# Five stores of zeros to the scratch rows, moved from the seventh round of stage A to behind its last modulation loads

## The chip, the cores and the metric

The kernel runs on one core of a Trainium2 chip. The metric is the device time of one execution in microseconds. The engines are TensorE (PE in the profile, its weight loads PEld), VectorE (DVE), ScalarE (ACT), GpSimd (POOL) and SyncE (SP). SP computes nothing: it issues nearly all DMAs, one after the other, and waits in that order.

## What is computed

One inference step of a hybrid layer in float32, for 256 prompt rows and 64 sample rows with a cache of 256 rows (model width 1024). Cut to what matters here:

```python
mod = silu(c) @ w_ada + b_ada          # shift1, scale1, gate1, shift2, scale2, gate2
h = rmsnorm(x) * (1 + scale1) + shift1
proj = h @ w_in                        # A: q|k|v, B: q|k|v, gate_A, gate_B
A = differential attention, 8 heads; B = stick-breaking attention, 16 heads
mix = sigmoid(gate_A) * (A @ w_oa) + sigmoid(gate_B) * (B @ w_ob)
x = x + gate1 * (mix @ w_out)
h2 = rmsnorm(x) * (1 + scale2) + shift2
x = x + gate2 * moe(h2)                # 1 of 4 groups, then 2 of its 8 experts
```

The expert stage writes each weighted expert row to a scratch tensor in memory, `expert_rows` (`y_dram`, 641 rows of 1024 floats: one row for what is dropped and two for each of the 320 tokens), and reads both rows of a token back. The five stores of zeros write rows 1 to 640 beforehand.

## The kernel before, in words

The kernel is a string of stages: the first modulation columns and the norm, stage A (differential attention), mixing A, stage B (stick-breaking attention), mixing B, the output product, the router, and the experts.

Stage A goes through eight heads in a software pipeline of eleven iterations, h = 0 to 10. Weights come as blocks of three times 128 columns (`raw`, two buffers, 1.5 MB); ACT rounds a block into `w_hi`, DVE takes the rest into `w_lo`, and TensorE multiplies with both parts (`mm3`, L635 to L637). In iteration h TensorE projects head h, transposes the queries and keys of head h - 1 (L811, L815), transposes the attention maps of the head before (L828) and multiplies with the values of head h - 3 (L640), whose result it transposes at L793. ACT copies projected rows into `stage[h % 2]`: at L1296 the sample rows (`stage_out(2, 0)`), for which it waits for `a_proj`, and for `a_stored`, `a_qkT` and `a_vkept` of head h - 2, since these read the same buffer. GpSimd applies the rotary embedding to `stage` (L2096 to L2110) and then releases `a_roped`. Beside all that, every iteration from h = 3 multiplies two blocks of the modulation weights (`ada_late`, two buffers of 1 MB, `ada_round`), the last one at h = 10.

At the end of stage A, mixing A begins: gate and `w_oa` blocks of 256 columns (1 MB each) go through the same `raw` buffers. Their first pair is loaded within SP's last two rounds, the second pair by the first pass of `mix_loads`. In the last iteration, h = 10, ACT does `split(0, ...)` of the second gate block (L1258) before anything else of the iteration, the squares of the last head's output (L1315) among it.

SP's order is written out by hand. In its rounds of stage A it issues, for head h: the weight load of head h + 2 (`a_weights`, L367; in the last two rounds the first mixing blocks, L389), when `split_done` and `a_proj` say that the buffer is free; `a_store(h - 1, ...)`, four stores of new keys and values from `stage` (L398 and L400), when `a_roped` says they are ready; the two cache loads; and the two modulation loads `load_late(h - 1, n)` (L377), each when `late_used` says that its buffer has been multiplied. The seventh round is h = 6, the eighth h = 7. Behind them come `a_store(7, 1)` and `load_late(7, n)`, and then `mix_loads` for the second gate block and the second `w_oa` block. The zero stores (L438) count on `late_moves`, for which SP waits in stage B (L491, 80), and TensorE, DVE and GpSimd behind the attention stages (144).

Of the kernel before, what the change touches and what calls it, by code (L numbers as in the profile page):

```python
# [7 lines left out]
P = 128  # L8
D = 1024
KD = D // P  # L10
SEQ, DEC, PAST = 256, 64, 256
TOK = SEQ + DEC
# [71 lines left out]
def build(nc, t_in, t_out):  # L84
    g = t_in
    ctx = ExitStack()
    with ctx:
        def sem(name):
            return ctx.enter_context(nc.semaphore(name))
# [5 lines left out]
        def place(name, shape, dt, at):  # L95
            assert at + 4 * int(np.prod(shape[1:])) <= end, name
            return nc.alloc_sbuf_tensor_at(name, shape, dt, offset=at)
# [83 lines left out]
        zero_rows = place("zero_rows", [P, D // 4], F32, (end - D) // 32 * 32)  # L181
# [101 lines left out]
        y_dram = nc.dram_tensor("expert_rows", [1 + 2 * TOK, D], F32).ap()  # L283
# [3 lines left out]
        setup_done = sem("setup_done")  # L287
# [73 lines left out]
        def _(sp):  # L361
# [11 lines left out]
            def load_late(h, n):  # L373

                if not (isinstance(h, int) and h == 0):
                    sp.wait_ge(late_used, 2 * h + n - 1)
                sp.dma_start(ada_late[n][:], w_ada3[:, :, bass.ds((8 + 2 * h + n) * ADA_COLS, ADA_COLS)]).then_inc(late_in[n], 16)  # L377
# [51 lines left out]
            with sp.Fori(1, 3) as i:  # L429
                for j in range(2):  # L430
# [2 lines left out]
                    a_cache_load(2 * i + j, j, False)  # L433
                    for n in range(2):
                        load_late(2 * i + j - 1, n)
            sp.wait_ge(setup_done, 3)
            for n in range(2 * TOK // P):
                sp.dma_start(y_dram[1 + n * P:1 + (n + 1) * P].rearrange("p (b n) -> p b n", b=4),  # L438
                             zero_rows[:].unsqueeze(1).broadcast_to([P, 4, D // 4])).then_inc(late_moves, 16)
            for j in range(2):  # L440
                sp.wait_ge(split_done, S_A + 7 + j)
                sp.wait_ge(a_proj, 3 * (6 + j) + 1)
# [5 lines left out]
            a_store(7, 1)  # L448
            for n in range(2):
                load_late(7, n)  # L450

            def mix_loads(gate_col, prj, s0, c):
                for j in range(2):
                    units = sp.to_reg(s0 + 2 * c - 1 + j)
                    sp.wait_ge(small_in, 16)
                    sp.wait_ge(split_done, units)
                    load_prj(j, prj if j else w_in3[:, :, gate_col:gate_col + D], c)
# [1794 lines left out]
```

## Time and profile before

| | us |
|---|---|
| median of 3 runs | 792.23 (790.97 to 793.19) |
| the profiled execution, its own time | 793.83 |
| its span, first to last instruction | 791.8 |
| TensorE busy | 704.6 (89%) |
| VectorE, ScalarE, GpSimd busy | 357.9, 269.2, 89.9 |
| bytes moved | 201.93 MB, mean 255 GB/s |

A row of a timeline gives the start in us from the span's start, the duration, the engine, the line of the kernel, the operation with what it writes and reads, and a count; in brackets stands the idle time of the engine just before it, and who ended that. SPq is SP's time for issuing a DMA, not the transfer's. The busy share is a mean over stages with different limits, so what counts is read from the rows around a change.

### The profile page before, as it was taken

To read this page: it belongs to the slowest core of one execution; us is meant where nothing else is said; L and a number is where in the kernel's file an instruction comes from. 1 tells how busy PE (TensorE), PEld (TensorE's weight loads), DVE (VectorE), ACT (ScalarE), POOL (GpSimd) and SP (SyncE) were. 2 spreads that over 40 slices of the span, in tenths; PEclk is the share of its full clock that TensorE was granted. 3 is DMA by queue.
4 is the path that set the end of the run, shared out by engine and by line. 5 is a ranking of instruction groups with operands and counts; after the bars stand their busy time and mean duration, and the time that the engine had idled before them with its cause. 6 is when DMAs were issued, how large, how long until landed. Compare 5 with 4: busy or idle time off the path is not lost.

```text
span 791.8 us, 13931 instructions
## 1 busy us (share of the span) xinstructions
PE 704.6 (89%) x5347; PEld 563.1 (71%) x5347; DVE 357.9 (45%) x570; ACT 269.2 (34%) x499; POOL 89.9 (11%) x151
## 2 busy tenths in 40 slices
PE   0699999998699999999997999968899999887786
PEld 0288789887599999999996999956555565554442
DVE  0475777766424343333433536562333423223138
ACT  0444665644344434445543343220111110101100
POOL 2002322222000001111111000012012121211100
PEclk9989999999989999999998999987999999999999
DMA  9959478794633976551314545798999999999993
GB/s 311 364 128 272 148 227 242 247 314 137 214 107 118 241 208 188 140 141 49 106 52 123 153 166 182 297 363 326 420 415 417 417 416 418 416 420 417 418 343 121
DMA packets 134217, 201.93 MB, mean 255 GB/s; under 512 B 11641, under 2 KB 115977, under 8 KB 121112
## 3 DMA queue, kind: packets, MB, share of 16 engines
q1 hardware_dynamic: 127096, 191.21, 68.7%
q0 software_dynamic: 5184, 8.20, 2.9%
q10 hardware_dynamic: 1888, 1.86, 0.8%
q8 instruction: 32, 0.52, 0.3%
q14 instruction: 17, 0.14, 0.1%
HBM read 193.80 MB, written 18.12 MB: 268 GB/s over the span
## 4 chain that ended last, share of the span: by engine, by line
PE 44%; issue 16%; SPq 13%; DVE 8%; ACT 7%; DMA 5%; DVEq 2%; ACTq 2%; POOL 2%; POOLq 1%
PE ps L640 22%; SPq L529 8%; PE ps L635 6%; PE ps L637 6%; PE ps L636 6%; SPq L539 4%; DMA e_w<-in_w 4%; ACT w_hi L1258 3%; DVE w_lo L1593 2%; DMA raw<-in_w_in 1%; SPq L438 1%; ACT sig_r L1392 1%; ACT z_na L1439 1%; DVEq L1841 1%; ACTq L1391 1%
## 5 line engine op out<-in xcount | busy, mean ns | idle before, releaser
L640 PE MATMUL ps<-e_w,xgT 128*64 128x256 f32 x1024 | 118.9, 390 | 10.9 <-DMA e_w<-in_w 6.7
L640 PEld LDWEIGHTS ps<-e_w,xgT 128*64 128x64 f32 x1024 | 78.7, 141 | 47.5 <-issue 16.8
L635 PE MATMUL ps<-hT_hi,w_hi 128*128 128x320 f32 x320 | 102.3, 320 | 3.0 <-DVE w_lo L1593 2.7
L1593 DVE TENSOR_TENSOR w_lo<-raw,w_hi 128x2048 fp32r<-128x2048 f32 (+1 forms) x26 | 68.1, 2619 | 76.3 <-ACT w_hi L1258 76.3
L637 PE MATMUL ps<-hT_hi,w_lo 128*128 128x320 f32 x320 | 99.6, 311 | 0.0
L636 PE MATMUL ps<-hT_lo,w_hi 128*128 128x320 f32 x320 | 99.5, 311 | 0.0
L1258 ACT ACTIVATE w_hi<-raw 128x2048 fp32r<-128x2048 f32 (+1 forms) x26 | 56.4, 2169 | 29.0 <-PE ps L637 25.8
L635 PEld LDWEIGHTS ps<-hT_hi,w_hi 128*128 128x128 f32 x320 | 60.8, 190 | 5.4 <-issue 4.1
L1961 DVE TENSOR_SCALAR h_e<-h_e 128x256 f32<-128x256 f32 x16 | 4.7, 295 | 129.5 <-ACT h_e L1507 129.5
L640 PE MATMUL ps<-e_w,hidT 128*64 128x512 f32 x256 | 58.5, 598 | 4.2 <-issue 3.4
L636 PEld LDWEIGHTS ps<-hT_lo,w_hi 128*128 128x128 f32 x320 | 60.7, 190 | 0.0
L637 PEld LDWEIGHTS ps<-hT_hi,w_lo 128*128 128x128 f32 x320 | 60.7, 190 | 0.0
L1507 ACT ACTIVATE h_e<-ps 128x256 f32<-128x256 f32 x16 | 6.1, 383 | 133.5 <-PE ps L640 133.5
L635 PE MATMUL ps<-w_hi,hT_hi 128*128 128x384 f32 x128 | 45.6, 356 | 0.0
L637 PE MATMUL ps<-w_hi,hT_lo 128*128 128x384 f32 x128 | 43.7, 341 | 0.0
L636 PE MATMUL ps<-w_lo,hT_hi 128*128 128x384 f32 x128 | 43.5, 340 | 0.0
L640 PEld LDWEIGHTS ps<-e_w,hidT 128*64 128x64 f32 x256 | 17.8, 136 | 34.4 <-issue 33.1
L635 PE MATMUL ps<-oT_hi,w_hi 128*128 128x320 f32 x128 | 40.6, 317 | 1.1 <-DVE oT_lo L1799 1.1
L636 PE MATMUL ps<-oT_lo,w_hi 128*128 128x320 f32 x128 | 40.2, 314 | 0.0
L637 PE MATMUL ps<-oT_hi,w_lo 128*128 128x320 f32 x128 | 40.1, 313 | 0.0
L1603 DVE TENSOR_TENSOR w_lo<-raw,w_hi 128x1536 fp32r<-128x1536 f32 (+1 forms) x20 | 33.5, 1697 | 9.9 <-ACT w_hi L1265 9.9
L2206 POOL DMA_INDIRECT expert_rows<-y_sb,idx x14 | 14.1, 1005 | 168.8 <-DVE y_sb L1974 161.4
(276 smaller groups left out, 1282.2 us busy)
## 6 DMA issues: line engine op xcount, KB each, us to landing
e_w<-in_w SPq DMA_DIRECT2D x94, 1024.0 KB, 23.7
raw<-in_w_in SPq DMA_DIRECT2D x45, 512.0 KB
ada_late<-in_w_ada SPq DMA_DIRECT2D x16, 1024.0 KB, 6.4
ada_first<-in_w_ada SPq DMA_DIRECT2D x8, 1024.0 KB, 22.0
raw<-in_w_in SPq DMA_DIRECT2D x8, 1024.0 KB
raw<-in_w_oa SPq DMA_DIRECT2D x4, 1024.0 KB
raw<-in_w_ob SPq DMA_DIRECT2D x4, 1024.0 KB
raw<-in_w_out SPq DMA_DIRECT2D x4, 1024.0 KB
```

The source lines that it names most:

```text
L438: sp.dma_start(y_dram[1 + n * P:1 + (n + 1) * P].rearrange("p (b n) -> p b n", b=4), zero_rows[:].unsqueeze(1).broadcast_to([P, 4, D // 4] ...
L529: sp.dma_start(ew[2 * q + half][w][:, ks, :], g[name].rearrange("e (p k) f -> e p k f", k=KD)[2 * p + half][:, ks, :]).then_inc(w3_late if ...
L539: sp.dma_start(ew[2 * q + half][2][:], g["w2"].rearrange("e (p m) d -> e p m d", m=2)[2 * p + half]).then_inc(w2_in[q], 16)
L635: nc.tensor.matmul(out, lhs_hi, rhs_hi, start=first, stop=False, skip_group_check=True)
L636: nc.tensor.matmul(out, lhs_hi, rhs_lo, start=False, stop=False, skip_group_check=True)
L637: return nc.tensor.matmul(out, lhs_lo, rhs_hi, start=False, stop=last, skip_group_check=True)
L640: return nc.tensor.matmul(out, lhs, rhs, start=first, stop=last, skip_group_check=True)
L1258: A(w_hi[j][:, :, 0:width], raw[j][:, :, 0:width], ACT.Copy).then_inc(split_hi, 1)
L1391: act.drain()
L1593: V.tensor_tensor(w_lo[j][:, :, 0:width], raw[j][:, :, 0:width], f32(w_hi[j][:, :, 0:width]), ALU.subtract).then_inc(split_done, 1)
L1603: last = V.tensor_tensor(w_lo[j][:, ks, 0:width], raw[j][:, ks, 0:width], f32(w_hi[j][:, ks, 0:width]), ALU.subtract)
L2206: G.indirect_dma_start(y_dram, bass.IndirectOffsetOnAxis(ap=idx[:, 1, p:p + 1], axis=0), y_sb[j][:], None, bounds_check=2 * TOK, oob_is_er ...
```

## The change

The five stores and the wait ahead of them move from before SP's seventh round of stage A to behind its last two modulation loads, and thus directly ahead of `mix_loads`. Each store writes 128 rows, 512 KB, from one row block of zeros in the on-chip memory, in pieces of 1 KB.

```diff
--- before.py
+++ after.py
@@ -433,10 +433,6 @@
                     a_cache_load(2 * i + j, j, False)
                     for n in range(2):
                         load_late(2 * i + j - 1, n)
-            sp.wait_ge(setup_done, 3)
-            for n in range(2 * TOK // P):
-                sp.dma_start(y_dram[1 + n * P:1 + (n + 1) * P].rearrange("p (b n) -> p b n", b=4),
-                             zero_rows[:].unsqueeze(1).broadcast_to([P, 4, D // 4])).then_inc(late_moves, 16)
             for j in range(2):
                 sp.wait_ge(split_done, S_A + 7 + j)
                 sp.wait_ge(a_proj, 3 * (6 + j) + 1)
@@ -448,6 +444,10 @@
             a_store(7, 1)
             for n in range(2):
                 load_late(7, n)
+            sp.wait_ge(setup_done, 3)
+            for n in range(2 * TOK // P):
+                sp.dma_start(y_dram[1 + n * P:1 + (n + 1) * P].rearrange("p (b n) -> p b n", b=4),
+                             zero_rows[:].unsqueeze(1).broadcast_to([P, 4, D // 4])).then_inc(late_moves, 16)
 
             def mix_loads(gate_col, prj, s0, c):
                 for j in range(2):
```

## Rows read from the trace of the kernel before

**Rows 1.** The page: the chain that ended last, shares of the span by line.
```profile
PE ps L640 22%; SPq L529 8%; PE ps L635 6%; PE ps L637 6%; PE ps L636 6%; SPq L539 4%; DMA e_w<-in_w 4%; ACT w_hi L1258 3%; DVE w_lo L1593 2%; DMA raw<-in_w_in 1%; SPq L438 1%; ACT sig_r L1392 1%; ACT z_na L1439 1%; DVEq L1841 1%; ACTq L1391 1%
```

**Rows 2.** Timeline of SP's DMA issues, then of GpSimd: start, duration, operation, count, idle before.
```profile
146.74 1.01 SPq L377 DMA_DIRECT2D ada_late<-in_w_ada  x2
147.97 7.24 SPq L438 DMA_DIRECT2D expert_rows<-zero_rows  x5
155.31 1.90 SPq L389 DMA_DIRECT2D raw<-in_w_in  x1
157.26 2.55 SPq L398 DMA_DIRECT2D out_a_k_prompt<-stage  x1
...
161.02 0.60 SPq L400 DMA_DIRECT2D out_a_v_sample<-stage  x1
...
151.65 0.60 POOL L2110 TENSOR_TENSOR stage<-rope_x,rope_y 128x192 f32<-128x192 f32 x1
```

**Rows 3.** Timelines of ACT and DVE in the steady rounds and the next.
```profile
126.34 0.66 ACT L1296 ACTIVATE stage<-ps 64x192 f32<-64x192 f32 x2
...
144.50 0.66 ACT L1296 ACTIVATE stage<-ps 64x192 f32<-64x192 f32 x2
...
166.62 0.66 ACT L1296 ACTIVATE stage<-ps 64x192 f32<-64x192 f32 x2 [3.83 <-issue]
...
138.18 1.75 DVE L1603 TENSOR_TENSOR w_lo<-raw,w_hi 128x1536 fp32r<-128x1536 f32 x1
```

**Rows 4.** Timeline of TensorE in the same rounds.
```profile
156.89 0.82 PE L828 MATMUL ps<-cst,amap 128*128 128x128 f32 x6
...
158.49 2.82 PE L640 MATMUL ps<-raw,xnT 128*64 128x192 f32 x32
...
173.47 0.65 PE L811 MATMUL ps<-cst,stage 128*128 128x128 f32 x4 [1.05 <-POOL stage L2110]
...
178.87 0.83 PE L828 MATMUL ps<-cst,amap 128*128 128x128 f32 x6
```

**Rows 5.** Windows: length, busy time of each engine, granted clock, DMA share, GB/s.
```profile
core 0: us, PE busy (x) PEld busy (x) DVE busy (x) ACT busy (x) POOL busy (x), PEclk, DMA share, GB/s
150.00:162.00 12.00, 12.00 (x97) 10.85 (x96) 8.08 (x14) 8.22 (x21) 2.51 (x6) 1.00 1.06 366
156.00:158.00 2.00, 2.00 (x18) 1.79 (x19) 2.00 (x2) 0.92 (x3) 0.00 (x0) 1.00 1.09 385
176.00:178.00 2.00, 2.00 (x8) 2.00 (x8) 2.00 (x3) 0.40 (x1) 0.00 (x0) 0.50 0.11 29
```

**Rows 6.** Timeline of SP from the end of stage A.
```profile
201.41 1.01 SPq L377 DMA_DIRECT2D ada_late<-in_w_ada  x2
202.84 1.14 SPq L389 DMA_DIRECT2D raw<-in_w_in  x1
...
284.64 0.43 SPq L489 DMA_DIRECT2D mod_rows<-modT  x1
```

**Rows 7.** Timeline of ACT at the end of stage A.
```profile
208.82 0.53 ACT L1339 ACTIVATE oT_hi<-ps,subln 128x320 fp32r<-128x320 f32 x1 [1.07 <-PE ps L793]
212.61 1.91 ACT L1258 ACTIVATE w_hi<-raw 128x2048 fp32r<-128x2048 f32 x1 [3.27 <-DMA raw<-in_w_in]
...
226.23 1.92 ACT L1258 ACTIVATE w_hi<-raw 128x2048 fp32r<-128x2048 f32 x1 [5.06 <-PE ps L637]
```

**Rows 8.** Timeline of TensorE from the end of stage A.
```profile
210.05 1.96 PE L640 MATMUL ps<-ada_late,c_cols 128*32 128x128 f32 x64
216.73 0.90 PE L793 MATMUL ps<-cst,o_n 128*128 128x128 f32 x3 [4.72 <-DVE o_n L1715]
```

**Rows 9.** Windows around two pauses of TensorE, and one in the mixing stage.
```profile
38.00:46.00 8.00, 6.00 (x35) 4.70 (x36) 7.90 (x28) 2.70 (x5) 0.00 (x0) 0.57 0.69 146
216.00:224.00 8.00, 6.49 (x28) 6.09 (x29) 3.30 (x3) 3.31 (x9) 0.00 (x0) 0.57 0.18 46
230.00:240.00 10.00, 10.00 (x70) 9.95 (x68) 2.42 (x2) 4.46 (x7) 0.00 (x0) 1.00 0.33 105
```

## The prediction

> **What bounds the kernel now.** I read the page first. Its chain of waits is mostly TensorE's products, with several lines of SP in it, L438 of the zero stores (1%) among them [rows 1]. The kernel is a string of stages with different limits, so the change is worth what it does where the stores leave and where they arrive. I then read SP's timeline around both places, the timelines of ScalarE (ACT) and TensorE beside it, and the DMA rates in windows.
>
> In the steady rounds of stage A, ACT's copy of the sample projection into `stage` (L1296) starts at 126.34 and 144.50, a round of 18.16 us [rows 3]. The next round breaks this. SP spends 7.24 us on issuing the five zero stores, the gate load follows at 155.31, and only then come the four stores of `a_store(5, 1)`, issued by 161.62 [rows 2]. These had been ready since 152.25, the end of GpSimd's last rotary addition (151.65 + 0.60) [rows 2]. ACT's next copy, into `stage[1]`, was due at 162.66; it came at 166.62, after an idle 3.83 us put down to "issue", which means that the profile names no engine [rows 3]. In the code this copy waits for `a_proj`, `a_stored[1]`, `a_qkT` and `a_vkept`; the sample projection on TensorE runs from 158.49 for 2.82 us, so it is done at 161.31 [rows 4], and the stores of the stage buffer are what is late. They end on the same saturated DMA queue: 366 GB/s over 150 to 162 us [rows 5].
>
> At the other end of stage A, ACT is the one who waits, and for a load: `split(0, ...)` of the second gate block starts at 212.61 after 3.27 us of idle, put down to the DMA of `raw` [rows 7]. This load was issued at 202.84, right behind the last two modulation loads at 201.41 [rows 6]. Behind ACT's split (1.91 us) are queued the squares of the last output (L1315), and behind them on TensorE the output transposes, which wait 4.72 us and start at 216.73 [rows 7, 8]. So the gate load sets the end of stage A. After it TensorE is busy nearly without gap through the mixing products, 10.00 of 10 us in 230 to 240 [rows 9]. Nothing there takes up a delay, and later stages start on semaphores, with no clock of their own.
>
> **Part by part: what leaves the seventh round.** The stores leave SP's queue ahead of its seventh and eighth rounds: 24 DMAs are now issued before them (in each of two rounds one weight load, four stores, two cache loads, two modulation loads; then four stores and two modulation loads). The weight load of L389 can go at 147.9, 7.3 us earlier; the row of DVE's split shows its gate open since 139.93 (138.18 + 1.75) [rows 3]. The stores of `a_store(5, 1)` then wait for GpSimd alone: 152.25 instead of 157.26. Ahead of them in the queue there are 3.1 MB instead of 5.8 MB from 146.74, at 366 GB/s some 8.6 us, so they land at about 157 to 158, ahead of ACT's need at 162.66. The gain at ACT is 166.62 - 162.66 = 3.96 us. On TensorE I take it where it has passed through: the map transposes (L828) start at 156.89 and 178.87; with the period of 18.16 they would be due at 175.05. So 3.82 us, in which there are waits (1.05 us for GpSimd's rotary addition) and then the low clock that follows, 0.50 in 176 to 178 [rows 4, 5]. From there to 201 the next rounds are a chain of TensorE, DVE and ACT with no DMA as releaser, so all of it moves up by 3.8 us. That is the gain, and only that: the chain of waits puts 7 us of SP's time on the path there, but what comes next after them (ACT ready, TensorE busy) is only 3.8 us earlier.
>
> **What arrives behind the last modulation loads.** The modulation loads wait for TensorE, so they go at 201.41 - 3.82 = 197.6. Behind them SP issues the five stores before it gets to `mix_loads`. Price: by SP's time 7.24 us [rows 2]; by bytes 5 x 524,288 = 2.62 MB, at 366 GB/s [rows 5] 7.2 us. The two agree, and the situation is the same as at 147 us (two modulation loads just ahead), so I take 7.2; bounds are 6.8 us (385 GB/s, the best row [rows 5]) and 8.1 us (323 GB/s: 3.15 MB, the two modulation loads and the gate load, in the 9.74 us from 202.84 to 212.58 [rows 6, 7], a dear end, since the start of the transfers lies in it). The gate load is issued at 202.84 - 3.82 + 7.3 = 206.3 and lands at 212.58 - 3.8 + 7.2 = 216.0. ACT would be ready for it at 209.35 - 3.8 = 205.5 (L1339 ends at 209.35 [rows 7]), so its wait grows from 3.3 to 10.4 us, and all the stores' time shows: the wait for the gate load was there already, and so there is no cover.
>
> A page's price is a little dearer. The Trainium skill (DMA: Bandwidth & Descriptors, "Measured") advises to batch DMAs to at least 1 MiB to get 75% of a peak of 436 GB/s, which for stores of half a MiB, below 327 GB/s then, makes at least 8.0 us, an estimate from that page; by it the sum would be +4.2 instead of +3.4. The trace does not agree: these very stores moved in windows of 366 and 385 GB/s [rows 5].
>
> **What is not touched.** The second mixing load (`w_oa`) stands right behind the gate load, 1.05 MB or 2.9 us at 366 GB/s; ACT takes it only when TensorE has finished with `w_hi[1]`, at 226.23, 13.6 us after the gate load's landing [rows 7], so it keeps some 10 us of cover, and both move alike. The next user of `late_moves` on SP is the wait for 80 behind the issue at 284.64 [rows 6], 70 us after the stores have landed; those for 144 come later still. SP's other work in these two rounds (cache loads, stores, modulation loads) waits on TensorE or GpSimd and not for SP.
>
> The clock: TensorE would stand still from 208.2 to about 220.1 instead of from 212.0 to 216.73. Before, the granted clock is 0.57 over 216 to 224, so the low level (0.50 of full, 1.2 GHz) held for some 6.9 of these 8 us; around the pause near 39 us it is 0.57 over 38 to 46 as well [rows 9], although that pause was another one. A longer pause at the low level costs nothing while nothing runs, and both episodes had the same length, so I put it at 0, with bounds of -0.7 and +0.8 us.
>
> **Sum.** -3.8 + 7.2 = +3.4 us. Against the profiled execution: span 791.8 to 795.2, its time 793.83 to 797.2 (2.0 us lie around the span). That execution is 1.6 us above the median of the runs, 792.23, so the forecast for the median is 792.23 + 3.4 = 795.6 us.
>
> **Rivals.**
> - *The gate load does not stand behind the stores* (faster). For it: stores write to memory and the load reads, on 16 DMA engines; were SP's issue short (0.4 us each where the queue is empty, as the issue of 0.43 us at 284.64 [rows 6]) and the load served beside them, it would land as now, and the 3.8 us stay: 788.4. Against it: at 157 to 166 us the stores behind the zero stores were late, which is the same dependence in the same queue [rows 2, 3]. It decides from the point where the stores hold the load up by less than 1.4 us. The Trainium skill (DMA: Bandwidth & Descriptors, "Queues, rings and completion order") says that completion isn't FIFO per issuing engine, though each DMA engine takes its ring's descriptors in order; its first half is for this rival, its second against. 7%.
> - *Partly held*: SP issues faster, or the load shares the bandwidth and is held up by 2 to 6 us: 790.5 to 794.5, hardly told from no change. 18%.
> - *The gain around 162 us does not come* (slower still): ACT's 3.83 us have another releaser that the profile hides, or the next wait stands at the same place. Then 7.2 us alone: 799.4. For it: the profile names only "issue". Against: all other inputs of that copy were there by 161.3 [rows 3, 4]. 10%.
> - That the change does nothing would need both terms at zero: both rows are waits that the moved instructions stand in, so I see no case for it beyond the second rival.
>
> **How the numbers follow.** My forecast has 65%, with an own range of 794.5 to 797.3 (bounds 6.8 to 8.1 and the clock). The range for 8 in 10 leaves out the first rival and most of the third: 791.5 to 798.0. 0.3% is 2.4 us, about what a measurement of this kernel can tell from no change: faster 0.07; within 0.21 (the second rival and a corner of the forecast); slower 0.72.
>
> **What the changed profile would show.** Around 162: no idle of ACT before L1296, L828 near 175.1, no low clock near 176. SP: five issues of L438 from 198.7 to 206, L389 at 206.3. ACT's split (L1258) near 216.0 with some 10 us of idle put down to the DMA of `raw`; the output transposes near 220.1; from there every row about 3.4 us later than before. Wrong would be: L438 issued in far less than 7 us, a gate load that lands before 214.5, a stall of ACT near 163 that stays, or another stall between 175 and 198.

## The result, and the profile after

The changed kernel took 798.52 us in the median of 7 runs (795.57 to 800.19), the kernel before 791.01 us in 7 runs of its own (787.80 to 793.19). The ratio is 1.0088 with an interval of 1.0063 to 1.0113. A second, longer comparison (the first experiment below) gave 1.0055, 1.0030 to 1.0081. So the change costs some 4 to 7 us, where I forecast 3.4. The median is 0.5 us above the upper end of my range for 8 in 10 (798.0) and 1.2 above that of my own forecast (797.3).

The page of the kernel after, its span and the lines of the chain:

```profile
span 796.7 us, 13931 instructions
...
PE ps L640 24%; SPq L529 8%; PE ps L635 7%; PE ps L637 7%; PE ps L636 7%; SPq L539 4%; DMA e_w<-in_w 4%; ACT w_hi L1258 3%; DVE w_lo L1593 2%; DMA raw<-in_w_in 1%; SPq L449 1%; ACT sig_r L1392 1%; ACT z_na L1439 1%; PE ps L828 1%; DVEq L1841 1%
```

The stores are L449 now and stand in the chain as before. SP's timeline:

```profile
146.07 1.01 SPq L377 DMA_DIRECT2D ada_late<-in_w_ada  x2
147.34 1.12 SPq L389 DMA_DIRECT2D raw<-in_w_in  x1
151.61 0.39 SPq L398 DMA_DIRECT2D out_a_k_prompt<-stage  x1
...
196.91 1.01 SPq L377 DMA_DIRECT2D ada_late<-in_w_ada  x2
197.97 7.52 SPq L449 DMA_DIRECT2D expert_rows<-zero_rows  x5
205.90 1.45 SPq L389 DMA_DIRECT2D raw<-in_w_in  x1
...
226.22 0.39 SPq L389 DMA_DIRECT2D raw<-in_w_in  x1
```

The weight load stands right behind the modulation loads of the seventh round (147.34), and the stores of the head before, which stood behind the zero stores until 161.62 [rows 2], are out from 151.61 on, as soon as GpSimd lets them. At the end of stage A the zero stores take 7.52 us of SP, and the gate load is issued at 205.90. ACT's timeline:

```profile
143.83 0.67 ACT L1296 ACTIVATE stage<-ps 64x192 f32<-64x192 f32 x2
...
162.00 0.66 ACT L1296 ACTIVATE stage<-ps 64x192 f32<-64x192 f32 x2
...
204.42 0.53 ACT L1339 ACTIVATE oT_hi<-ps,subln 128x320 fp32r<-128x320 f32 x1 [1.17 <-PE ps L793]
217.60 1.91 ACT L1258 ACTIVATE w_hi<-raw 128x2048 fp32r<-128x2048 f32 x1 [12.65 <-DMA raw<-in_w_in]
...
231.08 1.92 ACT L1258 ACTIVATE w_hi<-raw 128x2048 fp32r<-128x2048 f32 x1 [4.91 <-PE ps L637]
```

The copy at 162.00 has no idle before it; it came at 166.62 after 3.83 us [rows 3]. The split of the second gate block starts at 217.60 after 12.65 us of idle; that was 212.61 after 3.27 us [rows 7]. TensorE, the map transposes and the output transposes:

```profile
156.21 0.82 PE L828 MATMUL ps<-cst,amap 128*128 128x128 f32 x6
...
174.38 0.82 PE L828 MATMUL ps<-cst,amap 128*128 128x128 f32 x6
...
221.73 0.90 PE L793 MATMUL ps<-cst,o_n 128*128 128x128 f32 x3 [12.64 <-DVE o_n L1715]
```

The map transposes are 18.17 us apart; they were 21.98 [rows 4]. The output transposes wait 12.64 us where they waited 4.72 [rows 8]. This execution was 0.67 us ahead before the change could act (L1296 at 143.83 against 144.50 [rows 3]), so I measure from there: from that copy to the output transposes it takes 72.23 us before (216.73 - 144.50) and 77.90 after (221.73 - 143.83), 5.67 us more. From the output transposes to the end of the span it is 575.1 us before (791.8 - 216.7) and 575.0 after (796.7 - 221.7): nothing later adds or takes back anything above 0.1 us. Of the profiled executions the whole difference is 796.7 - 791.8 = 4.9 us, which is the 5.67 less the 0.67 of the head start and the 0.1 of the rest.

Windows of the kernel after:

```profile
core 0: us, PE busy (x) PEld busy (x) DVE busy (x) ACT busy (x) POOL busy (x), PEclk, DMA share, GB/s
150.00:162.00 12.00, 12.00 (x99) 10.84 (x97) 8.49 (x16) 8.37 (x21) 1.99 (x5) 1.00 0.68 217
176.00:178.00 2.00, 2.00 (x33) 1.88 (x35) 1.47 (x4) 0.16 (x1) 0.00 (x0) 1.00 0.04 8
202.00:204.00 2.00, 0.89 (x8) 0.65 (x7) 1.05 (x3) 1.00 (x3) 0.00 (x0) 1.00 0.95 281
204.00:206.00 2.00, 2.00 (x12) 2.00 (x11) 0.55 (x1) 0.53 (x1) 0.00 (x0) 0.51 1.06 368
206.00:208.00 2.00, 2.00 (x37) 1.74 (x40) 0.00 (x0) 0.00 (x0) 0.00 (x0) 0.64 1.09 385
221.00:229.00 8.00, 6.49 (x29) 6.09 (x30) 3.31 (x3) 3.31 (x9) 0.00 (x0) 0.57 0.17 44
```

In 150 to 162 us the queue is no longer full: 217 GB/s and a share of 0.68, against 366 and 1.06 [rows 5]. At the end of stage A it is full, with one dip to 281 GB/s. The granted clock of 0.51 and 0.64 in 204 to 208 costs nothing here: TensorE is through with its last products at 209.1 and then stands still until 221.73 all the same. After the output transposes the granted clock is 0.57 over 8 us, as it was [rows 9].

### The profile page after: what moved, and what is told of

Read it like the earlier page. It is cut to its first block, busy times and chain, and to the rows that moved or that the text cites. A ratio compares the mean times of both kernels' runs of the same rounds, so it can differ in the third digit from the quotient of the medians.

```text
span 796.7 us, 13931 instructions
## 1 busy us (share of the span) xinstructions
PE 703.6 (88%) x5347; PEld 564.7 (71%) x5347; DVE 358.1 (45%) x570; ACT 269.4 (34%) x499; POOL 89.9 (11%) x151
## 4 chain that ended last, share of the span: by engine, by line
PE 48%; issue 15%; SPq 13%; ACT 7%; DVE 6%; DMA 5%; DVEq 2%; POOL 2%; ACTq 2%; POOLq 1%
PE ps L640 24%; SPq L529 8%; PE ps L635 7%; PE ps L637 7%; PE ps L636 7%; SPq L539 4%; DMA e_w<-in_w 4%; ACT w_hi L1258 3%; DVE w_lo L1593 2%; DMA raw<-in_w_in 1%; SPq L449 1%; ACT sig_r L1392 1%; ACT z_na L1439 1%; PE ps L828 1%; DVEq L1841 1%
```

## Experiments

**The changed kernel again.** No edit.

> The changed kernel unchanged, for a second profile and a narrower ratio. In its first profile 15 of the 16 parts of the gate load have landed at 215.40 us and the last at 217.58, and a fetch of 16 KB of instructions starts at 209.00 on one of the DMA engines. Theory (the stores cost 7.5 us in the queue, and the fetch holds up one of the 16 engines by some 2 us more): again about 9.5 us from modulation loads to gate load beyond the 11.2 of before, of which 2 us for the last part alone. Rival (chance): the last part lands within 0.5 us of the others this time, and the cost is 7.5 us.

Measured: 796.52 us against 791.72, ratio 1.0055 (1.0030 to 1.0081). The modulation loads go at 197.45 and ACT's split starts at 218.27: 20.82 us, 9.6 more than the 11.20 of before (212.61 - 201.41 [rows 6, 7]). From the copy at 144.38 to the output transposes at 222.39 it takes 78.01 us. The trace has a landing time for each of the 16 parts of a transfer. Of those of the gate load, 15 have landed at 215.91 and the last at 218.24. So the 9.5 us came again, and the late last part with it; chance as the rival had it (within 0.5 us of the others) is out.

**The kernel before again.** No edit.

> The kernel before, unchanged, for a second profile and the spread of the comparison. Both theories: ratio 1.000 within 0.3%; ACT idle 3.3 us before the gate block's split, and 3.8 us before its copy at 166 us, if these waits are the kernel's and not one execution's.

Measured: 791.28 us, ratio 0.9996 (0.9975 to 1.0016). ACT idles 3.88 us before its copy at 165.04, and 3.36 us before the split at 211.19, 11.29 us behind the modulation loads. Both waits are the kernel's. From copy to output transposes it takes 72.44 us (215.31 - 142.87).

**The gain alone: stores behind all loads of mixing A.**

```diff
             for n in range(2):
                 load_late(7, n)
-            sp.wait_ge(setup_done, 3)
-            for n in range(2 * TOK // P):
-                sp.dma_start(y_dram[...], zero_rows[...]).then_inc(late_moves, 16)
...
             with sp.Fori(1, 4) as c:
                 mix_loads(6 * D, prj3[0], S_MIXA, c)
+            sp.wait_ge(setup_done, 3)
+            for n in range(2 * TOK // P):
+                sp.dma_start(y_dram[...], zero_rows[...]).then_inc(late_moves, 16)
```

> The stores leave the seventh round and go behind the last loads of mixing A, where the queue is idle (245 to 255 us in the kernel before). Theory (gain of 3.8 us in stage A, loss only because the gate load queues behind the stores): 3.8 us faster than before, 11 to 13 us faster than the changed kernel; ACT waits 3.3 us for the gate load as before. Rival (the gain around 162 us is not carried to the end): within 1 us of before.

Measured: 788.08 us against 791.97, ratio 0.9960 (0.9939 to 0.9980), a gain of 3.2 us by the ratio and 3.9 by the medians. SP at the end of stage A:

```profile
196.83 1.01 SPq L377 DMA_DIRECT2D ada_late<-in_w_ada  x2
198.25 0.97 SPq L389 DMA_DIRECT2D raw<-in_w_in  x1
199.54 2.39 SPq L389 DMA_DIRECT2D raw<-in_w_oa  x1
```

ACT and then TensorE in the same kernel:

```profile
143.77 0.66 ACT L1296 ACTIVATE stage<-ps 64x192 f32<-64x192 f32 x2
...
161.93 0.66 ACT L1296 ACTIVATE stage<-ps 64x192 f32<-64x192 f32 x2
...
207.83 1.91 ACT L1258 ACTIVATE w_hi<-raw 128x2048 fp32r<-128x2048 f32 x1 [3.05 <-DMA raw<-in_w_in]
...
211.95 0.55 PE L793 MATMUL ps<-cst,o_n 128*128 128x128 f32 x3 [4.52 <-DVE o_n L1715]
```

ACT's copy comes 18.16 us after the one before, and its wait for the gate load is 3.05 us, as before the change; the split starts 11.00 us behind the modulation loads. From copy to output transposes it takes 68.18 us, 4.05 less than before. The gain of the forecast is there in full and reaches the end.

**Order or bytes: stores behind the second pair of mixing loads.** Here `mix_loads` for c = 1 stands alone ahead of the stores, and the loop runs over the rest.

```diff
-            # wait and five zero stores
...
-            with sp.Fori(1, 4) as c:
+            mix_loads(6 * D, prj3[0], S_MIXA, 1)
+            # wait and five zero stores
+            with sp.Fori(2, 4) as c:
```

> The stores go directly behind the second gate load and the second w_oa load instead of directly ahead of them. Theory: the order in SP's queue decides, so the gate load lands about 11.2 us after the modulation loads' issue as before, and the kernel is 3.8 us faster than before. Rival (the bytes decide, whatever their order, since the transfers share the DMA engines): ACT waits for the gate load by 3 us or more longer than before, and the kernel is not faster than before.

Measured: 787.85 us against 791.97, ratio 0.9949 (0.9928 to 0.9971). SP, and ACT's split of the gate block:

```profile
197.90 1.01 SPq L377 DMA_DIRECT2D ada_late<-in_w_ada  x2
199.09 1.51 SPq L389 DMA_DIRECT2D raw<-in_w_in  x1
200.76 2.52 SPq L389 DMA_DIRECT2D raw<-in_w_oa  x1
203.32 9.89 SPq L458 DMA_DIRECT2D expert_rows<-zero_rows  x5
...
209.31 1.91 ACT L1259 ACTIVATE w_hi<-raw 128x2048 fp32r<-128x2048 f32 x1 [3.48 <-DMA raw<-in_w_in]
```

The same 2.6 MB are queued 4 us after the gate load, and it lands nearly as before: 11.41 us from the modulation loads to the split (11.20 and 11.29 in the kernel before), 3.48 us of idle. What stands ahead of the load in the queue decides. The rival of the forecast in which the load is served beside the stores is out: with them behind it the load is on time, with them ahead it waits for them. In this execution the modulation loads themselves went 0.9 us later after the copy than with the stores behind all loads, so from the copy to the output transposes it takes 69.51 us, 2.7 less than before; the medians of the two kernels agree.

**How the price grows: one, two and four stores ahead**, the others behind the loads of mixing A.

```diff
-            for n in range(2 * TOK // P):
+            for n in range(2):              # 1 and 4 in the other two
                 sp.dma_start(y_dram[...], zero_rows[...]).then_inc(late_moves, 16)
...
+            for n in range(2, 5):
+                sp.dma_start(y_dram[...], zero_rows[...]).then_inc(late_moves, 16)
```

> Two of the five stores stay ahead of the second gate load, three go behind the loads of mixing A. Theory A (each store ahead costs the same, 9.5 us for five, 1.9 us each): the gate load lands 3.8 us later than without stores, and the kernel stands within 0.5 us of before. Theory B (1.45 us each by bytes, plus a fixed part of some 2.3 us that comes with the mixture of stores and loads): 5.2 us later, 1.4 us slower than before.

> One store ahead of the second gate load, four behind the loads of mixing A. So far the time from the modulation loads' issue to the gate load's last part is 11.0 to 11.4 us with no store ahead, 16.5 with two, 20.7 with five. Theory (a step that comes with the first store, then 1.4 to 1.5 us each): 15 us, 3.7 us more than without. Rival (the first two cost 2.65 us each): 13.9 us.

> Four ahead, one behind the loads of mixing A. Both theories: 19.2 to 19.4 us from the modulation loads to the gate load; a step at the fifth store instead (the late last part comes with it) would give 17.6 us.

Measured: two ahead 794.03 us against 791.97, ratio 1.0022 (0.9998 to 1.0046); one ahead 791.72 against 792.67, ratio 0.9992 (0.9970 to 1.0015); four ahead 797.13 in one execution. SP and the split with four ahead:

```profile
197.43 1.01 SPq L377 DMA_DIRECT2D ada_late<-in_w_ada  x2
198.48 6.10 SPq L449 DMA_DIRECT2D expert_rows<-zero_rows  x4
...
215.43 1.91 ACT L1261 ACTIVATE w_hi<-raw 128x2048 fp32r<-128x2048 f32 x1 [10.06 <-DMA raw<-in_w_in]
```

The table counts from the issue of the last two modulation loads, in us. "Middle" is the median of the landing times of the gate load's 16 parts, "last" the last of them, 0.02 or 0.03 us before ACT starts.

| stores ahead | kernel | middle | last | last behind middle |
|---|---|---|---|---|
| 0 | before | 10.5 | 11.2 | 0.7 |
| 0 | before again | 10.5 | 11.3 | 0.7 |
| 1 | one ahead | 12.5 | 13.8 | 1.3 |
| 2 | two ahead | 14.5 | 16.4 | 2.0 |
| 4 | four ahead | 16.8 | 18.0 | 1.1 |
| 5 | after | 18.1 | 20.7 | 2.6 |
| 5 | after again | 17.9 | 20.8 | 2.9 |

With two stores the load came 5.2 us later, as theory B had it (a fixed part, then 1.45 us each), and the 3.8 us of a constant price missed. With one store that theory's 15 us missed, and the rival's 13.9 was met. With four, both had 19.2 to 19.4 and a constant price 18.8, and it was 18.0; 17.6, where the late last part comes with the fifth store, was nearest. The middle grows by 2.0, 3.9, 6.3 and 7.5 us for one, two, four and five stores, about 1.5 us each with a little more for the first two. What makes the price uneven is the last part, which lags behind by another amount in each. These are single executions of each kernel, and the one time of the kernel with four is no comparison.

**Is it the instruction fetch that holds the last part up?** In the stretch there is one fetch of instructions, a single packet of 16 KB on a queue of its own. It takes 0.96 us, which on one of the 16 DMA engines is the 0.2% that the view shows for these 24 us. The DMA view of the kernel after, 196 to 220 us:

```profile
q8 instruction: 1, 0.02, 0.2%
...
expert_rows<-zero_rows SPq DMA_DIRECT2D x5, 512.0 KB, 9.6
ada_late<-in_w_ada SPq DMA_DIRECT2D x2, 1024.0 KB, 6.6
```

```diff
             for s in (e_up, e_up, e_h, e_h, e_y, e_y, e_hT, e_hT):
                 pe.nop().then_inc(s, 1)
+            for _ in range(236):            # 128 in the control
+                pe.nop()
```

> The changed kernel with 236 empty instructions on TensorE at its start, where it waits for inputs. If the fetches are TensorE's and come every 256 instructions, this one comes as if 20 instructions later in the program, which is behind the last modulation products, when TensorE stands still until the gate load has landed. Theory: no fetch between 198 and 217 us, the last part of the gate load lands within 0.5 us of the others, and ACT's wait ends 2 us earlier; the kernel is 1 to 2 us faster than the changed one. Rival: the last part is late by 2 us all the same, so the fetch isn't its cause.

> The same with 128 empty instructions, the control: a fetch falls in the middle of the 256 instructions, near 202 us, in the same backlog. Theory: it still falls ahead of the gate load, so the last part is late by 1 to 2 us as in the changed kernel, and the time is within 1 us of it. Rival: as with 236, no difference between the two.

Measured: 797.93 us against 791.72, ratio 1.0075 (1.0046 to 1.0104), and 797.80, ratio 1.0093 (1.0058 to 1.0127). The experiment failed as a test: the fetch didn't move, so it isn't one that comes with the count of TensorE's instructions, as I had assumed, and neither kernel is faster than the changed one. It starts 12.04 and 12.35 us behind the modulation loads, and it was at 12.09 and 12.21 in the two executions of the changed kernel. The last part lags behind the fifteenth by 2.3 and 1.1 us, and by 2.2 and 2.3 in the changed kernel. With the fetch at the same place and of about the same length (0.96 us in all four), the lag differs twofold, so its length alone doesn't set it.

**Stores just ahead of the last modulation loads.**

```diff
             a_store(7, 1)
+            # wait and five zero stores
             for n in range(2):
                 load_late(7, n)
-            # wait and five zero stores
```

> The five stores directly ahead of the last two modulation loads instead of directly behind them, in a queue that is idle from 191 us until TensorE frees the first modulation buffer at 197. Theory (only what is still queued when the modulation and gate loads are issued costs): SP is through with the stores near 197.5, 0.6 us late, and some 2 us of transfers are left; the gate load's wait grows by 1 to 2.5 us, and the kernel is 1.5 to 3 us faster than before. Rival (five stores ahead of the gate load cost 9.5 us wherever they stand): 5 us slower than before.

Measured: 789.39 us against 792.67, ratio 0.9953 (0.9931 to 0.9975). SP and the split:

```profile
189.58 5.23 SPq L447 DMA_DIRECT2D expert_rows<-zero_rows  x5
196.42 1.75 SPq L377 DMA_DIRECT2D ada_late<-in_w_ada  x2
198.58 2.13 SPq L389 DMA_DIRECT2D raw<-in_w_in  x1
...
208.86 1.91 ACT L1258 ACTIVATE w_hi<-raw 128x2048 fp32r<-128x2048 f32 x1 [4.16 <-DMA raw<-in_w_in]
```

SP is through with the stores at 194.81, not near 197.5 as expected, and waits for TensorE. Most of the transfers have run in a queue that was idle; the last two stores land at 198.97 and 200.43, behind the issue of the modulation loads. The gate load's wait is 4.16 us, 1.1 more than with the stores behind it. Two DMAs further ahead, the same stores do not cost 9.5 us but 1. The kernel is 3.7 us faster than before by the ratio, where I had expected 1.5 to 3 (from copy to output transposes it takes 69.64 us, 2.6 less), and the difference to the kernel as changed is 1%.

**A version that beats both: the second gate load early.** Stores behind the loads of mixing A, and the load on which ACT waits taken ahead of the last modulation loads, since its buffer has long been free.

```diff
+            sp.wait_ge(split_done, S_MIXA + 1)
+            load_prj(0, w_in3[:, :, 6 * D:7 * D], 1)
             a_store(7, 1)
             for n in range(2):
                 load_late(7, n)
-            # wait and five zero stores
+            sp.wait_ge(split_done, S_MIXA + 2)
+            load_prj(1, prj3[0], 1)
...
-            with sp.Fori(1, 4) as c:
+            with sp.Fori(2, 4) as c:
                 mix_loads(6 * D, prj3[0], S_MIXA, c)
+            # wait and five zero stores
```

> The stores behind the loads of mixing A, and the second gate load issued before the stores of the last head and ahead of the last two modulation loads, as soon as its buffer is free; the second w_oa load stays behind them. Theory (the gate load sets the end of stage A): ACT's wait of 3.1 us ends, and the kernel is 3 us faster than with the stores moved alone, 6.5 to 7 us faster than before. Rival (TensorE's own chain of the last iteration is the next bound): 1 us or less.

Measured: 785.02 us against 791.72, ratio 0.9922 (0.9891 to 0.9952), 6.2 us faster than before by the ratio and 6.7 by the medians. SP, ACT's split and the output transposes:

```profile
180.49 1.30 SPq L389 DMA_DIRECT2D raw<-in_w_in  x1
...
196.88 1.01 SPq L377 DMA_DIRECT2D ada_late<-in_w_ada  x2
197.93 1.35 SPq L389 DMA_DIRECT2D raw<-in_w_oa  x1
...
205.06 1.90 ACT L1262 ACTIVATE w_hi<-raw 128x2048 fp32r<-128x2048 f32 x1
...
209.48 0.55 PE L797 MATMUL ps<-cst,o_n 128*128 128x128 f32 x3 [0.48 <-DVE o_n L1719]
```

The gate load goes at 180.49, the split has no idle before it, and the output transposes wait 0.48 us. From the copy at 143.78 to them it takes 65.70 us, 6.5 less than before and 2.5 less than with the stores moved alone.

## Why the forecast was right, and where it was off

**Gain around 162 us, 3.8 us: right.** The interval of the map transposes shrank by 21.98 - 18.17 = 3.81 us, ACT's idle and the low clock behind it are gone (granted clock 1.00 instead of 0.50 in 176 to 178), and with the stores out of the way altogether the kernel is 3 to 4 us faster. ACT's idle that the profile put down to "issue" was the wait for the stores of `stage[1]`: nothing but SP's queue changed. The rival in which this gain fails is out.

**No cover at the end of stage A: right.** ACT already waited for the gate load, and all of the delay shows: its idle grew by 9.4 us (3.27 to 12.65), TensorE's by 7.9 us.

**Issue and bytes of the five stores, 7.2 us: the term that was mis-sized.** SP's part was right (7.52 us against 7.24, gate load issued at 205.90 where I had 206.3). The landing was not: 20.69 us behind the modulation loads instead of 11.20, so the stores cost 9.49 us, more than my dear bound of 8.1. Of this, 7.49 us are what the first 15 parts lost (215.40 - 196.91 = 18.49 against 212.41 - 201.41 = 11.00), close to the price in bytes that I took from windows. Some 0.7 us of them do not lie in the stores: the second modulation load, issued just ahead of them, landed 8.58 us after the issue of the pair instead of 7.84. The other 2.0 us are the last part: it came 2.18 us behind the fifteenth, and 0.17 us before the change. A transfer is done when its last part has landed, and I priced it by a mean rate.

The seventh round of the kernel before, from which I took the price, has the same sequence: two modulation loads at 146.74, the five stores, then the first gate block. That block's middle part landed 18.2 us and its last 18.66 us behind the modulation loads (164.90 and 165.40), in the second execution 18.2 and 18.8. So the middle is the same as in the changed kernel (18.1 and 17.9), and what the changed kernel adds is the late part: 0.5 and 0.6 us behind the middle there, 2.6 and 2.9 here. Measured on that block, the price would have been 18.66 - 11.17 = 7.5 us.

The rival "partly held" had 2 to 6 us for the delay of the load, and is out with 9.5.

The estimate from the Trainium skill (DMA: Bandwidth & Descriptors, "Measured"), 8.0 us and a sum of +4.2, was the nearer one, but not for its reason: in the full stretch the rate is 368 and 385 GB/s in 204 to 208, and below 327 only in the dip of 281 in 202 to 204.

**The clock, 0: right.** TensorE's pause grew by 7.9 us, the low level afterwards cost the same.

**Sum: -3.8 + 9.5 = +5.7 instead of +3.4.** The profiles give 5.67 and 5.78 us from the copy to the output transposes (77.90 and 78.01 against 72.23), and the two ratios, 1.0055 and 1.0088, lie on both sides of 5.7 / 792 = 0.7%.

**Open:** what delays the last part. It is there in every execution with all five stores ahead (1.1 to 2.3 us behind the fifteenth in four). With two and four stores the fifteenth is late too: the last two parts land 1.7 and 2.0 us behind the middle with two, 0.9 and 1.1 with four. The depth of the queue alone doesn't do it, as the seventh round of the kernel before shows. The instruction fetch remains a suspect: no fetch falls between 129 and 180 us in the two executions of the kernel before, and in all seven with one to five stores ahead of the gate load, what landed before the fetch began had its last part at most 0.7 us behind the middle, while the gate load, which landed after, had 1.1 to 3.0. Against the fetch as the only cause: in the second execution of the kernel before, the last parts of two modulation loads (169.46 and 172.16) are 1.2 and 1.1 us behind the middle with no fetch near. No run moved the fetch, so its share is not shown.

## What to carry to other kernels

Background transfers belong behind the load for which an engine already waits, or in a hole of the queue that ends before that load is issued; what counts is what is still queued when the load is issued, and the same five stores cost nothing behind the two mixing loads, 1 us directly ahead of the two modulation loads, and 9.5 us between the two pairs. Before pricing a delay by bytes, ask who waits for the last part of the transfer, and look at when the last part of a like transfer landed, not at a mean rate alone; here even that left 2 us for one late part. And a wait that the profile puts down to "issue" can be read from the code's semaphores: take the one whose producer sits behind what is being moved.

## What the runs showed of the hardware

- One of the 16 parts of a 1 MB load can land 2.2 us behind the other 15 (217.58 against 215.40) in a queue with 5.8 MB in it, where it was 0.17 us behind in one with 3.1 MB. The Trainium skill (DMA: Bandwidth & Descriptors, "Latency and other measured facts") knows of DMA engines that are usually slower, and gives as its best guess a cause in descriptors written by GpSimd; these transfers were issued by SP, and the trace does not say on which engine the late part ran, so no run here shows whether it is the same.
- The landing times of the gate load's parts, sorted, in us:

```
after  214.50 214.61 214.67 214.78 214.79 214.81 214.90 214.96 214.99 215.06 215.13 215.14 215.21 215.36 215.40 217.58
before 211.57 211.63 211.72 211.72 211.79 211.80 211.81 211.87 211.88 211.96 211.98 212.04 212.07 212.21 212.41 212.58
```

- A run of reads in which stores are queued showed a dip of the rate, 281 GB/s in 202 to 204, between 366 before and 368 behind it; in each of the seven kernels and executions with stores between the modulation loads and the gate load a window of 2 us had 277 to 321 GB/s there, where the two executions of the kernel before had no less than 351 while the queue was full.
- SP's issue of a store of 512 KB took 1.5 us in a full queue (7.52 for five), 2.0 behind four loads (9.89 for five), and 1.05 where the queue was empty at first (5.23 for five), not the 0.4 of my first rival.
- Stores queued behind a load delay it a little: the second modulation load landed 8.4 to 8.8 us after the issue of the pair in the seven executions with stores right behind it, and 7.7 to 8.0 in the five with loads behind it.
